# Which engine adds a gathered expert row: rows 0, 8, 16, ... move from VectorE to TensorE

## The diff under test

TensorE's list of slots (modulo 8), for rows beside scored ones, gets the 0. VectorE then adds no row until the last 32 slots of tile 1, where the even ones stay with it. Of 256 added rows 240 go to TensorE and not 212. The first matmul into a tile's banks is now that of slot 0. Gathers, their order and the buffers are as they were.

```diff
 LAG = 2 * TOPK
-PE_ROWS = (1, 2, 3, 4, 5, 6, 7)
+PE_ROWS = (0, 1, 2, 3, 4, 5, 6, 7)
 PE_ROWS_ALONE = (1, 3, 5, 7)
```

## The computation

```python
def block(args):
    xt, it, gt = args                    # 128 tokens, their expert numbers, their gates
    u = jnp.take(u_tab, it, axis=0)      # rows to be scored
    act = jax.nn.gelu(jnp.einsum("td,tkd->tk", xt, u))
    v = jnp.take(v_tab, it, axis=0)      # rows to be added
    return jnp.einsum("tk,tkd->td", gt * act, v)
```

## The kernel as it stood

| what | value |
|---|---|
| time, median of 3 runs | 3162.79 us (3162.7 to 3163.9) |
| profiled execution, its own time | 3159.59 us |
| span of that execution in the trace | 3158.2 us |
| busy PE / DVE / ACT / POOL over the span | 90% / 71% / 34% / 37% |
| indirect gathers (software queue) | 442.97 MB |
| 2300 to 2400 us: busy PE / DVE, DMA | 81.06 / 77.20 us, 417 GB/s |
| last scored row is ready | about 3090 us |

### Its profile

How to read it: one execution, slowest core, us unless ns; L and a number is a source line. 1 busy time by engine, 2 the same in 40 slices (tenths; PEclk the granted TensorE clock), 3 DMA queues, 4 the chain that set the end, 5 groups by cost and what they waited for, 6 DMA issues and landing times.

```text
span 3158.2 us, 35486 instructions
## 1 busy us (share of the span) xinstructions
PE 2827.1 (90%) x12772; PEld 1979.5 (63%) x12772; DVE 2246.0 (71%) x3698; ACT 1063.1 (34%) x2147; POOL 1178.8 (37%) x1973
## 2 busy tenths in 40 slices
PE   6999999889999999999999999992888788878888
PEld 4677888556688888787876788881333333333333
DVE  5558887765767776556785565579877878778666
ACT  5454345224355544444513544421101010111101
POOL 6677888850000000000121000027555565554555
PEclk9999999999999999999999999996999898999999
DMA  9977585644647766555554463569999999999997
GB/s 379 386 280 271 203 273 194 239 160 153 200 128 257 245 219 198 192 190 195 174 175 121 175 229 121 173 251 421 417 418 417 418 417 415 409 418 410 418 417 283
DMA packets 297871, 873.41 MB, mean 277 GB/s; under 512 B 29233, under 2 KB 153521, under 8 KB 226993
## 3 DMA queue, kind: packets, MB, share of 16 engines
q1 hardware_dynamic: 216448, 417.56, 38.3%
q0 software_dynamic: 77024, 442.97, 34.5%
q10 hardware_dynamic: 4224, 10.62, 0.9%
HBM read 965.94 MB, written 17.96 MB: 312 GB/s over the span
## 4 chain that ended last, share of the span: by engine, by line
PE 63%; DVE 17%; DMA 14%; ACT 3%; issue 3%; POOL 0%; SPq 0%; ACTq 0%; POOLq 0%; DVEq 0%
PE lin L569 12%; PE lin L3572 10%; PE lin L494 7%; PE lin L496 6%; PE lin L495 6%; PE lin L571 6%; DVE arena L3749 4%; DMA arena<-in_peer_v,arena 4%; PE lin L395 4%; DMA ring<-in_peer_u,arena 3%; DMA ring<-in_peer_v,arena 3%; DMA arena<-in_peer_u,arena 2%; DVE weight_parts L452 2%; DVE scratch L916 1%; DVE ring L3749 1%
## 5 line engine op out<-in xcount | busy, mean ns | idle before, releaser
L452 DVE TENSOR_TENSOR weight_parts<-ring,weight_parts 128x512 fp32r<-128x512 f32 (+2 forms) x994 | 672.5, 690 | 466.7 <-ACT weight_parts L440 461.8
L440 ACT CAST weight_parts<-ring 128x512 fp32r<-128x512 f32 (+2 forms) x994 | 593.2, 607 | 698.0 <-PE lin L496 348.2
L569 PE MATMUL lin<-parts,weight_parts 128*128 128x512 f32 x1792 | 642.8, 402 | 13.2 <-DVE weight_parts L452 10.2
L3572 PE MATMUL lin<-ring,scratch 128*128 128x512 f32 x1136 | 532.1, 622 | 98.2 <-DMA ring<-in_peer_v,arena 49.9
L571 PE MATMUL lin<-parts,weight_parts 128*128 128x256 f32 x1792 | 503.3, 281 | 0.0
L3572 PEld LDWEIGHTS lin<-ring,scratch 128*128 128x128 f32 x1136 | 221.2, 199 | 404.7 <-issue 336.7
L494 PE MATMUL lin<-weight_parts,parts 128*128 128x512 f32 (+2 forms) x1092 | 419.3, 384 | 23.3 <-DVE weight_parts L452 15.7
L3749 DVE CUSTOM_DVE_ANT_0 arena<-ring,aux 128x2048 f32<-128x2048 f32 x146 | 333.8, 2286 | 126.4 <-DMA ring<-in_peer_u,arena 123.3
L496 PE MATMUL lin<-weight_parts,parts 128*128 128x512 f32 (+2 forms) x1092 | 410.6, 376 | 0.0
L495 PE MATMUL lin<-weight_parts,parts 128*128 128x512 f32 (+2 forms) x1092 | 410.3, 376 | 0.0
L569 PEld LDWEIGHTS lin<-parts,weight_parts 128*128 128x128 f32 x1792 | 338.4, 189 | 111.7 <-DVE weight_parts L452 16.0
(11 more groups left out here) (348 smaller groups left out, 3778.2 us busy)
## 6 DMA issues: line engine op xcount, KB each, us to landing
ring<-in_ada_row_loads SPq DMA_DIRECT2D x64, 1024.0 KB, 8.5
ring<-in_w_in_fourier SPq DMA_DIRECT2D x64, 1024.0 KB, 8.4
ring<-in_ada_front_loads SPq DMA_DIRECT2D x32, 1024.0 KB, 8.1
ring<-in_w_in_attn SPq DMA_DIRECT2D x32, 1024.0 KB, 6.8
ring<-in_w_out_fourier SPq DMA_DIRECT2D x16, 2048.0 KB, 8.0
ring<-in_w_in SPq DMA_DIRECT2D x24, 1024.0 KB, 7.3
ring<-in_mem_k_loads SPq DMA_DIRECT2D x16, 1024.0 KB, 9.7
ring<-in_w_out_attn SPq DMA_DIRECT2D x8, 2048.0 KB, 8.1
```

Of the source, the lines that this page charges most:

```text
L440: c.nc.scalar.copy(c.w_parts[:, q, 0, 0:L.per * w], weights_of(c, L, load, w, k)).then_inc(c.a_high.after(("high", L.name, i)), 1)
L452: c.nc.vector.tensor_tensor(c.w_parts[:, q, 1, 0:L.per * w], weights_of(c, L, load, w, k), c.w_parts[:, q, 0, 0:L.per * w].bitcast(F32), A ...
L569: c.nc.tensor.matmul(pairs(banks[j][:, :]), c.w_parts[:, q, 0, b], x, start=(k == 0), stop=False, skip_group_check=True)
L3572: mm = nc.tensor.matmul(X.sums[t][b][:, :], c.diag[:, X.diag_of(t, k), :], X.buf_of[t, 1, k][:, b * 512:(b + 1) * 512], start=(k == PE_ROW ...
```

## On the chip

The kernel needs nearly the same time, 0.23% more.

The changed kernel takes 3167.07 us (median of 20 runs, 3158.87 to 3173.71), the kernel before 3159.15 us beside it (20 runs, 3146.62 to 3167.7). The ratio is 1.0023, with a 95% interval of 1.0014 to 1.0032: slower by 7.3 us, 4.4 to 10.1 us. Runs of one kernel spread over 15 to 21 us here, so only many runs show it. In a second set of runs the same kernel came out at a ratio of 1.0015 (1.0005 to 1.0025).

A forecast was written before the change was run, and what follows sets the result against it. The prediction took the gathers to bound the kernel where the change acts. With 0 removed from the path and 0 added, and at most 1 to 4 us from better fed DMA, it forecast 3163 us, between 3156 and 3180 us.

The forecast's parts named there:

- The gathers bound the kernel, neither bytes nor order change.: In the alternating part gathers set the pace: DMA share 1.00 to 1.02 at 411 to 418 GB/s, bytes and order unchanged.
- There is room: a row of 3.42 to 3.73 us fits into a turn of 3.76 to 4.17 us.: In the alternating part, TensorE's added 96 to 104 us were said to just fit, tightly where few bytes move per turn.
- The row that VectorE added leaves TensorE a hole, and the moved row goes into it.: Before slot 89 TensorE idled 5.05 us, then took 5.62 us for a row; slot 88, there at 3058.34, would fill it.
- A steadier TensorE should hold its clock better.: After the hole before slot 89 a TensorE row took 5.62 us instead of 3.42; steadier work should hold the clock.
- If TensorE arrives at the last 32 rows with no backlog, nothing moves.: On the tail after the last scored row, TensorE having 3.21 us of slack: removed from the path 0, added 0.
- The way to a slower end that was named: In the alternating part TensorE becomes pace-maker: 224 rows at 3.91 us plus 14 head waits, 921 us against about 890.
- Within 0.2%: For the whole kernel's time: no difference that counts, chance 0.62, against 0.13 for faster and 0.25 for slower by over 0.2%.

## Looking back

### Why the prediction was close in time and wrong in one step

**The main cause.** The change made the kernel slower by 0.23% (7.3 us, 4.4 to 10.1 us). By the runs most of it comes from seven of the 28 moved rows: those right behind a place where TensorE is stopped for 3 to 12 us, because ScalarE, in order, waits for VectorE's scores or for the end of a tile before it makes the next diagonal. VectorE added such a row at once and freed its buffer. TensorE does it only after the stop, with its clock fallen; GpSimd, also in order, waits for that one buffer (5.1 to 6.2 us behind each of the seven stops) and holds back every later gather, and the transfers, which bound this part, run low: 336 GB/s over 8 us behind the turn of the tiles, where the kernel before moved 388. With those seven rows given back to VectorE GpSimd's waits of over 5 us were gone and the kernel took 3161.91 us, against 3165.15 for the change and 3160.49 for the kernel before on the same chip. With nothing moved but those seven the seven waits were there and it took 3164.68 us. With all 28 on TensorE and the diagonal of the row made before ScalarE's wait the waits were gone again and it took 3161.28 us.

**"The gathers bound the kernel, neither bytes nor order change."** Right, and the conclusion drawn from it was too quick. Bytes and order stayed; the moment at which a buffer comes free did not. What the gathers missed below 418 GB/s adds up to 5.9 us before and to 9.6 and 12.1 us in two profiles after.

**"There is room: a row of 3.42 to 3.73 us fits into a turn of 3.76 to 4.17 us."** Right on the average. A load that was simply too great would have slowed the kernel whichever row came first after a stop; with the same 240 rows on TensorE and only ScalarE's order changed, the loss was gone.

**"The row that VectorE added leaves TensorE a hole, and the moved row goes into it."** This is the step that failed. It was read from one hole, 5.05 us before slot 89, in the last stretch, in which VectorE no longer chooses experts. There the row was ready and TensorE was idle for want of the next one. For holes of that kind the step was right: from 2290 to 3070 us the kernel before had 17 holes of over 1.5 us that ended when a gathered row came in, the changed kernel in its first profile has none. Where TensorE's hole is a wait for ScalarE, no row can go into it: the row that VectorE took in that hole now stands behind it, and its buffer with it (seven waits of GpSimd of 5.1 to 6.2 us). The trace before showed both kinds (the longest, 12.01 us at the turn of the tiles, is a wait for ScalarE), and only one was looked at.

**"A steadier TensorE should hold its clock better."** Right: from 2400 to 2500 us the granted clock went from 0.95 to 1.00, from 2700 to 2800 us from 0.90 to 0.93. No gain shows from it; the gathers set the pace there (417 and 407 GB/s).

**"If TensorE arrives at the last 32 rows with no backlog, nothing moves."** It did arrive without one: it waited 3.02 us for ScalarE there, as against 3.21. But it arrived 6.1 us later, since the last scored row did (of which 2.8 us, in that profile, lay ahead of the change), and the 16 rows behind took 56.91 us and not 55.22. That 1.7 us was not in the sum. In every profile with 21 or 28 moved rows the tail has 56.91 us, in the two with none or seven 55.22.

**The way to a slower end that was named**, TensorE as pace-maker with waits for ScalarE at each head, near 3194 us, had the right partner, ScalarE, and the wrong price. It charged 3.91 us to every row and a wait to every head, some 31 us more than the part took. The loss is 7.3 us, and by the runs most of it comes from a few buffers at a few stops.

**The numbers.** 3163 us was forecast and 3167.07 measured, inside the range of 3156 to 3180 us. "Within 0.2%" was held likeliest at 0.62; the ratio of 1.0023 lies just past it, on the side that was given 0.25; the second set's 1.0015 lies within it, so the runs do not decide between the two. That 3163 came so near is in part luck: it started from three runs of the kernel before with a median of 3162.79 us, and twenty put that kernel at 3159.15.

**What stays open.** With the seven rows back, or the diagonal ahead, the profiles still show 1.7 to 1.8 us more from first gather to last score and 1.7 us more in the tail, 3.4 to 3.5 in all; the runs say 0.6 us, with an interval of about -3 to +4 us. Whether the other 21 rows cost anything can't be told from them. The 1.7 to 1.8 us are not lost by late buffers: the gather of the last scored row is issued as soon after the first gather as in the kernel before (967.2 and 967.1 us, against 967.3), and then takes longer. In the chains of waits (start, us, what), the kernel before, the one with the seven rows back and the one with the diagonal ahead:

```profile
3070.19 17.51 DMA arena<-in_peer_u,arena
...
3071.01 19.48 DMA arena<-in_peer_u,arena
...
3069.25 19.41 DMA arena<-in_peer_u,arena
```

The changed kernel has this too (19.48 and 19.88 us in its two profiles). So of its 3.2 and 5.5 us between first gather and last score only 1.4 and 3.7 are gone with the seven rows back, less than the runs suggest; why the last gather takes longer was not tried.

### What to carry to other kernels

Before a piece of work is moved to an engine with free time, ask what that engine's idle time is: waiting for the piece that comes next (then it can take more), or stopped by an engine that works in order (then the piece waits as well, with all that it holds). Where transfers bound a stage, follow the buffer: who frees it, when, and which in-order queue stands behind it. And the order of two instructions on a third engine, here gelu and diagonal on ScalarE, can be worth as much as the split of the load between the other two.

### What the runs showed of the hardware

- Two waits of the same length, ahead of the same work, left TensorE's clock at different levels. Before the last 16 rows it waited 3.02 us in the changed kernel and 3.21 us in the kernel before. Windows of the first 6 us of those rows (the third number from the end is the granted clock), the changed kernel:

```profile
3098.00:3104.00 6.00, 5.69 (x10) 2.44 (x11) 5.24 (x7) 1.39 (x5) 3.43 (x2) 0.72 1.00 391
```

and the kernel before:

```profile
3092.00:3098.00 6.00, 5.78 (x14) 2.68 (x15) 5.50 (x7) 1.44 (x5) 4.58 (x3) 1.00 0.98 388
```

  A clock of 0.72 over 6 us is 3.4 us at the lower level of 1.2 GHz, which does 1.7 us less work: the tail's 1.7 us. What TensorE did before differs too. Before, it ran without a break from 3062.5 to 3089.0 us, catching up after its hole of 5.05 us; in the changed kernel it followed the gathers in ones and twos, with waits of 0.4 to 1.0 us between them from 3055 us on. That this is why the clock fell was not tried by a run of its own, and other reasons, such as the moment at which the wait began, are not shut out; the two profiles with none or seven moved rows have the tail without the fall, and the four with 21 or 28 have it with 1.7 us more.
- A gather is issued in 0.99 us, but took 2.34 us at 2717.31 us, beside VectorE's multiply-add of two operands. Of the 512 gathers 82 took over 1.2 us before: 43 overlapped with such a multiply-add, 31 with a score that still read both operands from SBUF (scores of the first rows of a tile), 8 with another VectorE instruction of two SBUF operands. After, when VectorE does 16 multiply-adds in place of 44, 52 gathers did, and all of these overlapped with one of the three too. The Trainium skill, page "SBUF — State Buffer", section "Who interferes with whom", says that a VectorE instruction with two SBUF inputs contends with a GpSimd instruction that reads SBUF; the trace agrees, with one limit: 23 short gathers of the kernel before overlapped with a multiply-add as well, and all but one of them had begun before it. A gather that began inside a multiply-add ended 0.85 to 0.88 us after it (the one at 2717.31 us at 2719.65, the multiply-add at 2718.79). The quicker issue brought no time here, because the length of an issue was not what the gathers waited for.
